# New order tables for the four engines of a hybrid attention and RWKV-7 layer

**Trace summary.** The page is one execution under the profiler, slowest core; times in us unless marked ns, Lnnn a source line. Parts: engine busy times, 40 slices in busy tenths (PEclk is TensorE's granted clock), DMA queues, the critical chain, the costliest instruction groups (busy, mean ns, idle before and its releaser), DMA issues.

```text
span 447.2 us, 15135 instructions; the slowest of 8 cores (443.6 to 447.2 us)
## 1 busy us (share of the span) xinstructions
PE 414.5 (93%) x6554; PEld 356.1 (80%) x6554; DVE 316.4 (71%) x501; ACT 246.1 (55%) x410; POOL 166.0 (37%) x182
## 2 busy tenths in 40 slices
PE   6999999999999989988888898899998999999993
PEld 5787888888999878877778787777887788888882
DVE  1873945544698587685857576785489899999993
ACT  4951000000536166756566675657735888787871
POOL 3737886322377384644636262730210000000000
PEclk9799999999999999999999999999999999999998
DMA  7999112111051001222222221223146999999911
GB/s 219 326 268 278 40 47 53 57 44 53 35 122 18 3 3 46 58 51 51 52 51 52 50 69 47 61 51 74 50 142 170 292 327 341 336 320 321 335 53 47
DMA packets 17842, 56.06 MB, mean 125 GB/s; under 512 B 3952, under 2 KB 3952, under 8 KB 17776
## 3 DMA queue, kind: packets, MB, share of 16 engines
q1 hardware_dynamic: 17776, 55.09, 41.1%
HBM read 54.56 MB, written 0.52 MB: 123 GB/s over the span
## 4 chain that ended last, share of the span: by engine, by line
PE 55%; issue 27%; ACT 6%; DVE 5%; POOL 4%; DMA 1%; POOLq 0%; SPq 0%; ACTq 0%; DVEq 0%
PE bank L1633 16%; PE bank L1580 16%; PE bank L1557 6%; PE chain L1585 4%; PE bank L1552 3%; POOL rn L1041 2%; PE chain L1892 2%; ACT GX L656 2%; ACT VU L656 2%; PE chain L1866 1%; DVE w_lo L1244 1%; PE chain L1876 1%; PE chain L1580 1%; POOL wu_lo L957 1%; DMA w_raw<-in_w_units 1%
## 5 line engine op out<-in xcount | busy, mean ns | idle before, releaser
L1244 DVE TENSOR_TENSOR w_lo<-w_raw,w_hi 128x1024 fp32r<-128x1024 f32 x72 | 85.4, 1222 | 4.2 <-ACT w_hi L656 1.6
L656 ACT ACTIVATE w_hi<-w_raw 128x1024 fp32r<-128x1024 f32 x72 | 75.4, 1063 | 15.4 <-PE bank L1952 9.0
L656 ACT ACTIVATE wu_hi<-w_raw 128x1024 fp32r<-128x1024 f32 x20 | 20.9, 1055 | 80.6 <-PE bank L1580 58.9
L957 POOL TENSOR_TENSOR wu_lo<-w_raw,wu_hi 128x512 fp32r<-128x512 f32 (+1 forms) x20 | 43.2, 2163 | 57.1 <-ACT wu_hi L656 57.0
L656 ACT ACTIVATE GX<-bank 128x512 f32<-128x512 f32 (+1 forms) x80 | 39.9, 551 | 19.3 <-PE bank L1633 19.1
L1244 DVE TENSOR_TENSOR ET<-bank,level 128x256 f32<-128x256 f32 x80 | 30.0, 416 | 26.2 <-PE bank L1633 26.2
L1020 POOL TENSOR_TENSOR ss<-ss,neg_half 128x1 f32<-128x1 f32 (+1 forms) x3 | 2.8, 926 | 110.5 <-DVE ss L1535 92.1
L1633 PE MATMUL bank<-GX,ET 64*64 64x128 f32 (+1 forms) x1024 | 33.4, 260 | 3.7 <-DVE ET L1244 2.0
L1633 PE MATMUL bank<-ET,GX 64*64 64x64 f32 x1280 | 32.0, 220 | 3.0 <-ACT GX L656 2.0
L1198 DVE TENSOR_TENSOR z_tmp<-bank,rs1b 128x512 f32<-128x512 f32 x17 | 11.0, 687 | 31.5 <-PE bank L1580 31.5
L1633 PEld LDWEIGHTS bank<-ET,GX 64*64 64x64 f32 x1280 | 28.3, 134 | 6.2 <-ACT GX L656 4.3
(11 more groups left out here) (252 smaller groups left out, 1050.9 us busy)
## 6 DMA issues: line engine op xcount, KB each, us to landing
w_raw<-in_w_rest SPq DMA_DIRECT2D x56, 512.0 KB, 8.9
w_raw<-in_w_units SPq DMA_DIRECT2D x20, 512.0 KB, 10.2
w_raw<-in_w_rest SPq DMA_DIRECT2D x128, 64.0 KB, 2.3
xs<-in_x_t SPq DMA_DIRECT2D x8, 512.0 KB, 11.1
x<-in_x_own SPq DMA_DIRECT2D x1, 512.0 KB, 4.9
gf_s<-in_g_final SPq DMA_DIRECT2D x1, 512.0 KB, 6.7
out<-y_out SPq DMA_DIRECT2D x2, 256.0 KB, 2.2
w2a_s<-in_w2a SPq DMA_DIRECT2D x1, 256.0 KB, 14.9
```

The costliest lines, as they stand in the source:

```text
L656: return nc.scalar.activation(o, i, f, **kw)
L957: G.tensor_tensor(flat(wu_lo[n % UNIT_RING][:])[:, c], w_raw[n % RAW][:, c], flat(wu_hi[n % UNIT_RING][:])[:, c].bitcast(F32), ALU.subtrac ...
L1244: return V.tensor_tensor(o, a, b, op)
```

**Starting point.**

| | before |
|---|---|
| median of 3 runs | 447.42 us (447.31 to 459.99) |
| the profiled execution's own time | 448.91 us |
| its span on the slowest core | 447.2 us |
| TensorE matmul busy | 414.5 us (93%) |
| VectorE busy | 316.4 us (71%) |
| ScalarE busy | 246.1 us (55%) |
| GpSimd busy | 166.0 us (37%) |

**Task.**

```python
# x [1, 1024, 1024]; 8 attention heads with 2 kv heads, window 128; 8 RWKV heads of 64
h = rms_norm(x, attn_norm_g)
z = h @ w_in                       # columns split between the two mixers
attn_out = sliding_window_attention(q, ka, va, attn_sinks)
zs = zr + (zr_prev - zr) * rwkv_mu # token shift
# RWKV-7: S = S * w + (S a) b^T + v k^T ; y = S r, then group norm, bonus and gate
rwkv_out = rwkv7_time_mix(...)
x = x + concat([attn_out, rwkv_out]) @ w_out
h = rms_norm(x, mlp_norm_g)
x = x + square(relu(h @ w_up)) @ w_down
out = rms_norm(x, final_norm_g)
```

**Change tried.** The four engines' tables (head, repeated tile, tail) are written anew. Every step is there as often as before; only the places in the lists change, and with them the border between head, repeated tile and tail. No step's own code changes.

```diff
--- before.py
+++ after.py
@@ -77,84 +77,82 @@
 
 PE_HEAD = [
     ("proj", 9), ("proj", 10), ("lora", 0), ("proj", 11), ("ssq", 0), ("proj", 12), ("proj", 13), ("tr_v", 0),
-    ("proj", 14), ("proj", 15), ("rx", 0), ("proj", 16), ("proj", 17), ("proj", 18), ("ln", 0), ("lb", 0),
-    ("lora", 1), ("proj", 19), ("a0", 0), ("b0", 0), ("ssq", 1), ("a1", 0), ("b1", 0), ("tr_0", 0), ("lakv", 0),
-    ("a2", 0), ("b2", 0), ("rx", 1),
+    ("proj", 14), ("proj", 15), ("proj", 16), ("rx", 0), ("proj", 17), ("proj", 18), ("ln", 0), ("lb", 0),
+    ("lora", 1), ("proj", 19), ("a0", 0), ("b0", 0), ("ssq", 1), ("a1", 0), ("b1", 0), ("tr_0", 0), ("a2", 0),
+    ("b2", 0), ("rx", 1), ("lakv", 0),
 ]
 PE_TILE = [
-    ("a3", 0), ("b3", 0), ("tr_1", 0), ("as0", 0), ("b4", 0), ("a4", 0), ("tr_v", 1), ("a5", 0),
-    ("lb", 1), ("u0", 0), ("ln", 1), ("lora", 2), ("bu0", 0), ("a0", 1), ("b0", 1), ("ssq", 2), ("as1", 0), ("a1", 1),
- ("b1", 1), ("u1", 0), ("rx", 2), ("b2", 1), ("a2", 1), ("lakv", 1), ("bu1", 0),
-    ("tr_0", 1),
+    ("a3", 0), ("b3", 0), ("as0", 0), ("tr_1", 0), ("b4", 0), ("a4", 0), ("tr_v", 1), ("a5", 0), ("lb", 1),
+    ("u0", 0), ("ln", 1), ("lora", 2), ("bu0", 0), ("b0", 1), ("a0", 1), ("ssq", 2), ("as1", 0), ("b1", 1),
+    ("a1", 1), ("u1", 0), ("rx", 2), ("b2", 1), ("a2", 1), ("lakv", 1), ("tr_0", 1), ("bu1", 0),
 ]
 PE_TILES = 6
 PE_TAIL = [
-    ("a3", 6), ("b3", 6), ("tr_1", 6), ("as0", 6), ("b4", 6), ("tr_v", 7), ("a4", 6), ("sc0", 7),
-    ("lb", 7), ("a5", 6), ("sc1", 7), ("u0", 6), ("mrb", 7), ("bu0", 6), ("bonus", 7), ("ln", 7), ("sc2", 7),
-    ("as1", 6), ("a0", 7), ("b0", 7), ("sc3", 7), ("a1", 7), ("b1", 7), ("tr_0", 7), ("u1", 6), ("a2", 7),
-    ("b2", 7), ("pt0", 7), ("bu1", 6), ("b3", 7), ("tr_1", 7), ("a3", 7), ("mrk", 7), ("lakv", 7), ("vt", 0),
-    ("as0", 7), ("a4", 7), ("b4", 7), ("pt1", 7), ("a5", 7), ("pt2", 7), ("pt3", 7), ("yk0", 7),
-    ("u0", 7), ("o_a", 7), ("bu0", 7), ("o_b", 7), ("as1", 7), ("yk1", 7), ("u1", 7), ("ys1", 7), ("ys0", 7),
-    ("oT", 7), ("yu", 7), ("out0", 7), ("gate", 7), ("out1", 7), ("out2", 7), ("out3", 7), ("outT", 7),
+    ("a3", 6), ("tr_1", 6), ("b3", 6), ("as0", 6), ("tr_v", 7), ("b4", 6), ("a4", 6), ("sc0", 7), ("lb", 7),
+    ("a5", 6), ("sc1", 7), ("ln", 7), ("u0", 6), ("mrb", 7), ("sc2", 7), ("bu0", 6), ("a0", 7), ("b0", 7),
+    ("bonus", 7), ("as1", 6), ("sc3", 7), ("a1", 7), ("b1", 7), ("u1", 6), ("tr_0", 7), ("a2", 7), ("b2", 7),
+    ("pt0", 7), ("bu1", 6), ("b3", 7), ("a3", 7), ("tr_1", 7), ("mrk", 7), ("vt", 0), ("lakv", 7), ("a4", 7),
+    ("b4", 7), ("pt1", 7), ("as0", 7), ("a5", 7), ("pt3", 7), ("pt2", 7), ("u0", 7), ("yk0", 7), ("o_a", 7),
+    ("bu0", 7), ("o_b", 7), ("as1", 7), ("yk1", 7), ("u1", 7), ("ys1", 7), ("ys0", 7), ("oT", 7), ("yu", 7),
+    ("gate", 7), ("out0", 7), ("out1", 7), ("out2", 7), ("out3", 7), ("outT", 7),
 ]
 DVE_HEAD = [
-    ("ev", 9), ("lh", 11), ("lh", 12), ("xw0", 0), ("aa0", 0), ("ev", 10), ("lh", 13), ("lh", 14), ("ev", 11),
-    ("ssm", 0), ("t2", 0), ("xw2", 0), ("ev", 12), ("cs", 0), ("dm", 0), ("lh", 15), ("ev", 13), ("k2", 0),
-    ("lh", 16), ("ev", 14), ("lh", 17), ("kk", 0), ("ev", 15), ("at", 0), ("kt", 0), ("ev", 16), ("lh", 18),
-    ("ev", 17), ("ev", 18), ("lh", 19), ("E0", 0), ("xw0", 1), ("G0", 0), ("ev", 19), ("aa0", 1), ("xw2", 1),
-    ("ET0", 0), ("ssm", 1), ("cs", 1), ("ET1", 0), ("dm", 1), ("t2", 1), ("ET2", 0), ("kk", 1), ("k2", 1), ("ET3", 0),
-    ("at", 1), ("ET4", 0),
+    ("lh", 11), ("ev", 9), ("lh", 12), ("xw0", 0), ("ev", 10), ("ev", 11), ("xw2", 0), ("lh", 13), ("ssm", 0),
+    ("cs", 0), ("lh", 14), ("aa0", 0), ("lh", 15), ("ev", 12), ("lh", 16), ("ev", 13), ("t2", 0), ("dm", 0),
+    ("ev", 14), ("lh", 17), ("ev", 15), ("lh", 18), ("ev", 16), ("kk", 0), ("k2", 0), ("kt", 0), ("ev", 17),
+    ("at", 0), ("lh", 19), ("ev", 18), ("E0", 0), ("xw0", 1), ("aa0", 1), ("G0", 0), ("xw2", 1), ("cs", 1),
+    ("ET0", 0), ("ssm", 1), ("dm", 1), ("ET1", 0), ("ev", 19), ("ET2", 0), ("kk", 1), ("t2", 1),
 ]
 DVE_TILE = [
-    ("kt", 1), ("E0", 1), ("G0", 1), ("xw0", 2), ("st0", 0), ("ET0", 1), ("ssm", 2), ("aa0", 2), ("xw2", 2),
-    ("cs", 2), ("ET1", 1), ("dm", 2), ("t2", 2), ("kk", 2), ("ET2", 1), ("k2", 2), ("st1", 0), ("ET3", 1), ("ET4", 1),
-    ("at", 2),
+    ("ET3", 0), ("k2", 1), ("at", 1), ("ET4", 0), ("kt", 1), ("E0", 1), ("G0", 1), ("xw0", 2), ("aa0", 2),
+    ("ET0", 1), ("st0", 0), ("ssm", 2), ("xw2", 2), ("cs", 2), ("ET1", 1), ("kk", 2), ("dm", 2), ("ET2", 1),
+    ("st1", 0), ("t2", 2),
 ]
 DVE_TILES = 6
 DVE_TAIL = [
-    ("kt", 7), ("sc0", 7), ("E0", 7), ("sc1", 7), ("mrb0", 7), ("st0", 6), ("mrb1", 7), ("G0", 7), ("sc2", 7),
-    ("ET0", 7), ("sc3", 7), ("m", 7), ("ET1", 7), ("ET2", 7), ("ET3", 7), ("st1", 6), ("mrk0", 7), ("mrk1", 7),
-    ("ET4", 7), ("split0", 7), ("den", 7), ("st0", 7), ("split1", 7), ("o", 7), ("split2", 7), ("split3", 7),
-    ("split_a", 7), ("mu", 7), ("var", 7), ("gate", 7), ("yn", 7), ("yg", 7), ("split4", 7), ("split_b", 7),
-    ("split5", 7), ("split6", 7),
+    ("k2", 7), ("ET3", 6), ("kt", 7), ("at", 7), ("ET4", 6), ("sc0", 7), ("E0", 7), ("sc1", 7), ("G0", 7),
+    ("mrb0", 7), ("mrb1", 7), ("sc2", 7), ("st0", 6), ("ET0", 7), ("split0", 7), ("sc3", 7), ("ET1", 7),
+    ("m", 7), ("ET2", 7), ("st1", 6), ("ET3", 7), ("mrk0", 7), ("mrk1", 7), ("ET4", 7), ("split1", 7),
+    ("split2", 7), ("den", 7), ("st0", 7), ("o", 7), ("split3", 7), ("split_a", 7), ("mu", 7), ("var", 7),
+    ("gate", 7), ("yn", 7), ("yg", 7), ("split4", 7), ("split_b", 7), ("split5", 7), ("split6", 7),
 ]
 ACT_HEAD = [
-    ("hi", 11), ("I0", 0), ("tw", 0), ("hi", 12), ("hi", 13), ("ksq", 0), ("aa1", 0), ("hi", 14), ("xw1", 0),
-    ("hi", 15), ("pm", 0), ("Vtok", 0), ("e2", 0), ("hi", 16), ("tw", 1), ("pe", 0), ("hi", 17), ("rw", 0),
-    ("dpe", 0), ("hi", 18), ("hi", 19), ("xw1", 1), ("ksq", 1), ("LX0", 0), ("aa1", 1), ("LX1", 0), ("kb0", 0),
-    ("pm", 1), ("tw", 2), ("rw", 1), ("LX2", 0), ("e2", 1), ("dpe", 1), ("LX3", 0), ("kb1", 0), ("pe", 1),
-    ("LX4", 0), ("Vtok", 1), ("R0", 0), ("TT", 0), ("ksq", 2), ("U0", 0), ("xw1", 2), ("LX0", 1), ("R1", 0),
-    ("aa1", 2), ("rw", 2), ("LX1", 1), ("U1", 0), ("e2", 2), ("pm", 2), ("LX2", 1), ("tw", 3), ("kb0", 1),
-    ("LX3", 1), ("kb1", 1), ("dpe", 2), ("LX4", 1),
+    ("hi", 11), ("hi", 12), ("tw", 0), ("hi", 13), ("ksq", 0), ("xw1", 0), ("hi", 14), ("hi", 15), ("hi", 16),
+    ("aa1", 0), ("hi", 17), ("Vtok", 0), ("hi", 18), ("rw", 0), ("e2", 0), ("hi", 19), ("dpe", 0), ("I0", 0),
+    ("pm", 0), ("tw", 1), ("ksq", 1), ("tw", 2), ("xw1", 1), ("pe", 0), ("LX0", 0), ("pm", 1), ("aa1", 1),
+    ("LX1", 0), ("kb0", 0), ("rw", 1), ("LX2", 0), ("LX3", 0), ("dpe", 1), ("kb1", 0), ("e2", 1), ("R0", 0),
+    ("LX4", 0), ("Vtok", 1), ("pe", 1), ("TT", 0), ("U0", 0), ("xw1", 2), ("ksq", 2), ("LX0", 1), ("aa1", 2),
+    ("R1", 0), ("rw", 2), ("LX1", 1), ("pm", 2), ("U1", 0), ("LX2", 1), ("kb0", 1), ("dpe", 2), ("tw", 3),
+    ("e2", 2), ("LX3", 1), ("R0", 1), ("kb1", 1), ("LX4", 1), ("TT", 1), ("ksq", 3), ("Vtok", 2), ("U0", 1),
 ]
 ACT_TILE = [
-    ("Vtok", 2), ("pe", 2), ("R0", 1), ("TT", 1), ("ksq", 3), ("U0", 1), ("xw1", 3), ("LX0", 2), ("R1", 1),
-    ("aa1", 3), ("rw", 3), ("LX1", 2), ("U1", 1), ("e2", 3), ("pm", 3), ("LX2", 2), ("tw", 4), ("kb0", 2),
-    ("LX3", 2), ("kb1", 2), ("dpe", 3), ("LX4", 2),
+    ("pe", 2), ("xw1", 3), ("LX0", 2), ("R1", 1), ("aa1", 3), ("rw", 3), ("LX1", 2), ("U1", 1), ("e2", 3),
+    ("pm", 3), ("LX2", 2), ("kb0", 2), ("dpe", 3), ("tw", 4), ("LX3", 2), ("kb1", 2), ("LX4", 2), ("R0", 2),
+    ("TT", 2), ("ksq", 4), ("Vtok", 3), ("U0", 2),
 ]
 ACT_TILES = 4
 ACT_TAIL = [
-    ("pe", 6), ("R0", 5), ("Vtok", 6), ("TT", 5), ("U0", 5), ("ksq", 7), ("xw1", 7), ("LX0", 6), ("R1", 5),
-    ("aa1", 7), ("LX1", 6), ("rw", 7), ("U1", 5), ("e2", 7), ("pm", 7), ("LX2", 6), ("kb0", 6), ("LX3", 6),
-    ("kb1", 6), ("dpe", 7), ("R0", 6), ("Vtok", 7), ("e1", 7), ("LX4", 6), ("split0", 7), ("pe", 7), ("TT", 6),
-    ("split1", 7), ("U0", 6), ("bonus", 7), ("gs", 7), ("R1", 6), ("LX0", 7), ("split2", 7), ("LX1", 7), ("p0", 7),
-    ("kb0", 7), ("U1", 6), ("LX2", 7), ("pt0", 7), ("p1", 7), ("kb1", 7), ("LX3", 7), ("p2", 7), ("vt", 0),
-    ("LX4", 7), ("pt1", 7), ("p3", 7), ("TT", 7), ("R0", 7), ("pt2", 7), ("pt3", 7), ("U0", 7), ("split3", 7),
-    ("R1", 7), ("U1", 7), ("oT", 7), ("ysq", 7), ("split4", 7), ("split5", 7), ("split6", 7), ("outT", 7),
+    ("pe", 6), ("aa1", 7), ("LX0", 6), ("xw1", 7), ("R1", 5), ("rw", 7), ("LX1", 6), ("U1", 5), ("pm", 7),
+    ("e2", 7), ("LX2", 6), ("e1", 7), ("kb0", 6), ("dpe", 7), ("kb1", 6), ("LX3", 6), ("Vtok", 7), ("pe", 7),
+    ("LX4", 6), ("split0", 7), ("split1", 7), ("R0", 6), ("TT", 6), ("U0", 6), ("bonus", 7), ("LX0", 7),
+    ("gs", 7), ("split2", 7), ("R1", 6), ("LX1", 7), ("U1", 6), ("kb0", 7), ("p0", 7), ("LX2", 7), ("pt0", 7),
+    ("p1", 7), ("p2", 7), ("split3", 7), ("kb1", 7), ("LX3", 7), ("vt", 0), ("p3", 7), ("LX4", 7), ("pt1", 7),
```

(16 more changed lines are left out.)

**Outcome.** The kernel now needs 0.93% more time.

| | before | after |
|---|---|---|
| median | 447.37 us (446.19 to 459.99, 4 runs) | 451.54 us (450.46 to 452.31, 4 runs) |
| ratio to before | | 1.0093, 95% interval 1.0061 to 1.0125 |
| the profiled execution's own time | 448.91 us | 452.31 us |
| its span on the slowest core | 447.2 us | 450.5 us |
| mean span of the 8 cores | 445.2 us | 447.5 us |

The new tables are slower by 4.2 us, 0.93%. The page names the slowest core, core 3 before and core 6 after.

The account below looks back on a forecast made before the run. The prediction took TensorE to bound the kernel, idling 18.4 us ahead of the weight stream, of which about an eighth would go: 447.4 - 2.4 = 445.0 us, 8 times in 10 between 439.5 and 450.0 us.

Parts of the forecast that it names:

- TensorE bounds the kernel, and what happens ahead of the weight stream reaches the end one for one: Weight stream: TensorE busy 40.00 of 40 us, so whatever the tables save or lose ahead of it reaches the end.
- Many short waits, none over 0.9 us, of which an eighth goes: TensorE's waits: 2.1 us in 5 for turned norms, 4.6 us in 11 unexplained; about an eighth of all idle goes.
- the 2.4 us of gain: Ahead of the weight stream: 18.4 x 0.13 of TensorE's idle time was to go, 2.4 us.
- 18.4 us of idle time: TensorE's idle time, 14.26 us in the six repeats and 4.10 us in the last tile; about the ceiling of a gain.
- Each swap costs one operation, 0.68 to 0.85 us: Every tile: each swap moves one result earlier and one later by one VectorE operation, 0.68 to 0.85 us.
- strongest way to a loss: Level-factor chain: TensorE pays aa0 (0.69 us) ahead of ET0 and at (0.68 us) ahead of ET4, seven tiles, 9.6 us.

Follow-up runs that it names:

- the same repair in one list more: Kernel after, with VectorE's at moved back behind ET4 in the repeats and in the tail too: 452.86 us, ratio 1.0115.

**Why the prediction was wrong.**

The prediction was 445.0 us with a range of 439.5 to 450.0 us; measured were 451.54 us, 0.93% over before. It gave 0.06 to a time over 2% slower and 0.86 to one within 2%, and that last one happened, but on the other side of zero.

**The main cause.** In the repeated list of VectorE the step at (negated key times decay, two operands in SBUF) now stands ahead of the level factor ET4. There it meets GpSimd's bt (the product of the b keys and the growth, two operands in SBUF), which reads SBUF too, and is held up: in 33 of the 40 meetings of the profiled execution it took 1.75 to 1.78 us where it takes 0.68 alone (1.42 us in the mean over the six repeats, the first of which has no meeting). ET4 comes late, TensorE's product a5, which needs it, waits 0.77 us a tile in place of 0.14, and a repeat takes 21.11 us in place of 20.55. That this is the cause, and not the lists of the other engines, is shown from three sides. In the 7 meetings in which bt was held up in place of at, with all lists the same, TensorE idled at most 0.17 us ahead of a5, and 1.01 us in the mean of the 33. With at put back behind ET4 in the repeats alone the ratio to before falls from 1.0093 to 1.0030. With the new lists left alone and bt written as a constant, which reads nothing, it falls to 1.0024, while the same constant in the old kernel changes nothing (0.9995). The old kernel with only k2 and at moved ahead of ET4 is at 1.0100, so VectorE's list alone can make such a loss; but there at also waits for a factor that ScalarE makes late, and with bt constant 1.0074 is left, so most of that run's loss is not the meeting.

**TensorE bounds the kernel, and what happens ahead of the weight stream reaches the end one for one.** This held. TensorE is busy 40.00 of 40 us in the stream in both kernels, and its busy time is 414.5 and 414.4 us.

**Many short waits, none over 0.9 us, of which an eighth goes.** This is the step that failed, and it had no row behind it: the 2.4 us of gain were a share of 18.4 us of idle time, not the price of a move. In the repeats the idle time rose from 2.39 to 2.87 us a tile. The reading of the waits was not complete either: the same list had one wait of 1.4 us for a level factor, ahead of the product a3 of the first repeat. This one the new lists did take away (ahead of a3 0.27 us a tile, now below 0.03, and nearly all of it in the first repeat). Other small gains came ahead of the product u0 (0.38 to 0.20 us a tile) and in the tail (49.39 to 49.13 us). They did not make up for a5 and for ln, a later product that reads at, whose idle time rose from 0.17 to 0.62 us. Of ln's rise only some 0.1 us is at's: with at back in its place 0.47 to 0.53 us are left.

**Each swap costs one operation, 0.68 to 0.85 us.** The prediction's strongest way to a loss, 457.0 us, was that TensorE pays for aa0 ahead of ET0 and for at ahead of ET4 in each of seven tiles. It named the right place, at ahead of ET4, but its sizing was wrong twice, and the sum that gave 445.0 us had no price for this move at all. It added 0.69 us for aa0; the old kernel with aa0 and st0 in their old places lost just as much (1.0100), so these are not needed for such a loss. And it priced at with the 0.68 us that it takes alone. In the kernel before, 0.91 us of idle time of VectorE ahead of ET4 and 0.42 us between ET4 and a5 leave room for 1.33 us, and k2 and at take 1.21 to 1.28 us together. The run with bt constant shows that they fit: at ahead of ET4 for 0.68 us, idle time ahead of a5 0.18 us. What costs is what at takes beyond that. The move was thus sized by a duration from a place with no GpSimd operation beside it, and the other engine's timeline at the new place was not read. It would have shown bt from 184.86 to 186.14 us, in the gap.

**The slowest core.** In the two profiled executions the mean span of the cores rose by 2.3 us, the slowest one's by 3.3 us, and the kernel's time by 4.2 us between the medians. This is no widening between the cores that the new lists bring: the profiled execution of the kernel after has 7.9 us between its fastest and its slowest core, its other three 2.0, 4.2 and 3.6 us, and the kernel before has 4.5 us in the mean of 21. The profiled execution of the kernel before was 1.9 us longer in its mean core than those 21; over all executions the mean core rose by 4.8 us. On two of the eight cores (0 and 6) of the profiled kernel after the clock was granted at 1.2 GHz for 3.4 us in the repeats; on core 6 TensorE had been busy 16.89 of 20 us ahead of it. Such a drop costs that core at most 1.7 us, half of 3.4. It is not the cause: core 4 had none there and took 21.52 us a repeat, and the old kernel with at moved had none on any core and was 1.0% slower.

**What stays open.** The last 0.25 to 0.3%, about 1.2 us, are left in both repaired kernels, although their repeats took 20.55 us as in the profiled execution of the kernel before and their tails 0.2 to 0.3 us less. They are not spread between the cores alone: over all their executions the slowest core is 1.0 us above that of the kernel before, and the mean core 0.7 us with bt constant and 0.4 us with at put back. With at put back one wait of 0.6 us is known: in the first repeat at meets bt behind ET4 and lb, the product that reads at, waits. The long profiled execution of the kernel before may hide the rest (the same kernel with bt constant had 20.34 us a repeat in an execution of usual length), but that is not shown.

**What to carry to other kernels.**

When an operation of VectorE with two SBUF operands is moved, read GpSimd's timeline at its new place: two operations that never met may meet there, and the wait is booked as busy time, so look for a mean duration that grew at equal shape and count (0.68 to 1.42 us) before the wait lists. What fits ahead of an operation on the chain is the gap ahead of it and the slack behind it (0.91 and 0.42 us here), and the gap may be in use by the neighbour engine already. A mean can mix two outcomes: list the single instructions, since those that went the other way are an experiment that the trace holds already (7 of 40 here). Put a repair only where the test needs it and cut the time by stage: the same repair in one list more hid its gain behind a new wait of 1.70 us.

**What the runs showed of the hardware.**

- VectorE's scalar_tensor_tensor on two 128x512 f32 tiles in SBUF takes 0.68 us alone and up to 1.78 us beside a GpSimd tensor_tensor; beside a GpSimd memset it takes 0.68 us. Which of the two loses depends on who starts: with VectorE's k2 0.06 us ahead, GpSimd's bt took 1.75 us and not 1.28. Where at and bt began within 0.03 us of each other at took 0.68 us and bt 1.83; with bt 0.035 us or more ahead at took 1.76.
- The new lists did not only add meetings, they moved them from one side to the other: in the recurrence GpSimd's xw<-dm,xw went from 1.62 to 1.28 us and rt<-aa,kk from 1.72 to 1.33, while VectorE's at, in the mean of all seven tiles, went from 0.68 to 1.32 and keys_b<-k,e from 0.68 to 1.15. GpSimd's page total fell by 2.3 us, VectorE's rose by 12.5. The sum of the engines' busy times says nothing of which one is on the chain.
- Eight cores with one program differed by 2.0 to 7.9 us in span in the four executions of the kernel after. In the two profiled executions the fastest core of the slower kernel (442.6 us) was ahead of every core of the kernel before (443.6 us at best), so one core of one execution compares nothing.
